# A hybrid decoder layer on eight cores: the order of the first splits in the feed-forward network, and which queue brings the first operands

## The chip, the cores and the metric

The kernel runs on the 8 cores of one Trainium2 chip. Each core runs the same program on its own 128 tokens of the prompt and on one of the eight sample rows; the cores do not speak to each other. The time of a run is that of its slowest core, in device microseconds (us). Three runs of the kernel before took 279.94, 279.94 and 280.43 us, a median of 279.94 us.

## The reference

One layer of a decoder, for a prompt of 1024 tokens of width 1024 and for 8 single sample tokens with a state of their own. Everything is float32. Cut to what is computed:

```
hn = rmsnorm(x, g_mix)
proj = hn @ w_in                       # q, k, v, o (512 columns each), 8 gate columns, u (512 columns)
h, C1, n1, m1 = mlstm_chunkwise(q, k * dh**-0.5, v, i_pre, f_pre, C0, n0, m0, 128)
h_m = head_rmsnorm(h, g_head) * sigmoid(o)
p = (multiscale_pool(u_ext, pos0) @ w_pool) * pool_scale
x = x + concat(h_m, p) @ w_out
h2 = rmsnorm(x, g_ffn)
x = x + (silu(h2 @ w_gate) * (h2 @ w_up)) @ w_down      # inner width 2816 = 22 blocks of 128
y = rmsnorm(x, g_final)
```

It returns y for the prompt and for the samples, and the final states (C, n, m and the last 15 rows of u).

## The kernel before, in words

The instructions of each engine are written out by hand in one block per engine, and semaphores order them between engines. `STEPS` names the counters and what raises them; `at("name")` is the value to wait for. SyncE (SP) issues nearly all transfers, in the order of its block, and a transfer whose buffer is still in use makes SP wait, with all that stands behind it. ScalarE (ACT) issues a few of its own, on a second queue.

**Start.** A core needs k, v and the gates of all earlier tokens ("history", 7 tiles of 128 tokens, `HT`) and of its own tile. The weights for it, `w_kv`, come in 8 chunks of 128 channels (516 KB each). Chunk and tokens are each split into a high part and a low part, and a product is the sum of three matmuls (high by high, low by high, high by low): `kv_tokens`, line 1259. The first two history tiles go through all chunks together, channel block by channel block: for block 0, tile 0 and tile 1 take turns, high parts first. So the second matmul group already needs the first piece of tile 1. ACT makes the high parts (`hi`, line 610, multiplied by the norm's vector `g_mix`; `first_hi`, line 622), VectorE (DVE) the low parts of the weights (`lo`, line 788), GpSimd (POOL) those of the tokens (line 542). Until data is there TensorE (PE) runs `WARM_UP` matmuls on ones (line 1265, two passes each). SP's queue brings the first piece of history tile 0, the packed small vectors `vecs` (of which `g_mix` is one), the first piece of tile 1, weight chunk 1, and so on; ACT's queue brings weight chunk 0 in two halves. On ACT the order is: high part of tile 0's piece, of chunk 0 (two halves, after `vecs`), of tile 1's piece, of chunk 1.

**FFN.** There are 22 blocks f (`FT`). For each, PE multiplies the normed tokens with 128 columns of the gate and of the up weights (`plain`, line 1178, 32 passes in all), and later `down(f)` adds its product with 128 rows of `w_down` to the output: three matmul terms of two halves, line 1436. `down` needs the hidden values split (`hid_hi` on ACT line 762, `hid_lo` on DVE line 1148) and the block of `w_down` split (`wd_hi` on ACT line 743, `wd_lo` on DVE line 1104). PE's order is: gate and up of blocks 0, 1 and 2, then `down(0)`, `down(1)`, then gate and up of block 3, `down(2)`, and so on. Blocks 0 to 2 (`RAW_FROM`) use tokens that aren't divided by their norm yet; for these DVE multiplies the result with the reciprocal root (`gu`, line 1130), and ACT's sigmoid reads that (line 755). The root comes from ACT (line 748), its reciprocal from DVE (line 1122). ACT needs another function table for the root than for the sigmoid, so it loads a table before each of the two. For the sample row DVE multiplies each block of `w_down` with one hidden value and sums up (`sample_part`, lines 1112 and 1115). Before the change, blocks 0 and 1 of `w_down` are split ahead of the root and its reciprocal, and in the loop DVE runs for block f: `gu`, `prod`, `hid`, (for f = 0 the normed tokens `xn2n`, line 1144), `hid_lo`, `sample_part(f)`, split of `w_down` block f + 2.

The FFN's weights come in 66 chunks of 512 KB into 20 slots. A slot of gate or up weights is free when its matmuls are done, one of `w_down` when its `sample_part` is done (`chunk_used`):

```python
            f, part = divmod(j - J_GU, FFN_CHUNKS)
            return (gate_done, gu_done, s_prod)[part], f + 1
```

**End.** ACT scales the first half of the prompt's output, DVE the second; SP stores the second half, the first half, and the sample's output, and waits for all stores.

Of the kernel before, what the change touches and what calls it, by code (L numbers as in the profile page):

```python
# [21 lines left out]
ACT = mybir.ActivationFunctionType  # L22
ALU = mybir.AluOpType
# [23 lines left out]

VEC_COLS = (("g_mix", KT), ("g_ffn", KT), ("g_final", KT), ("g_head", H), ("pool_scale", G), ("b_tok", 2 * H),
            ("b_row", 1), ("m0", 1), ("n0", H), ("buf", G * BUF))
# [3 lines left out]
def spans(cols):  # L53
# [37 lines left out]
    "act_heads": "k_by_tok w_exp h_squared",  # L91
    "act_roots": "ffn_std roots_loaded y_squared*2 y_std s_y_sum y_first s_y_std",
    "dve_norm": "wg_scaled own_ssq wg_lo*2 own_rstd own_xn own_hn hist_rstd hist_coef std_out",
# [16 lines left out]
def trunk_program():  # L110
# [11 lines left out]
    vecs_d = inp("vecs", [P, NVEC])  # L122
    consts_d = inp("consts", [P, NCONST])
    w_kv_d = inp("w_kv", [KT, P, KV])
    w_g_d = inp("w_g", [P, KT, 2 * H])
# [29 lines left out]

    vecs = place("vecs_sb", [P, NVEC])
    consts = place("consts_sb", [P, NCONST])
    ones = place("ones", [P, P])
# [105 lines left out]
    x_total = place("x_total", [P, N])  # L264
    root = place("root", [P, 1])
    xn2n = place("xn2n", [P, KT, N])
# [20 lines left out]
    with ExitStack() as ctx:  # L287
# [16 lines left out]

        vecs_in, consts_in, x_own_in, wg_in, C_in = (sem(n) for n in ("vecs_in", "consts_in", "x_own_in", "wg_in", "C_in"))
# [4 lines left out]
        stored = sem("stored")  # L310
        rows_out, rows_in = sem("rows_written"), sem("rows_in")
# [88 lines left out]
        FIRST_MORE = {J_MORE: ((kv_done, HT + 1), (xh_lo, HT)), J_MORE + NMORE[0] + NMORE[1]: (at("outer_done"), (row_ssq, HT))}  # L400
        WARM_UP = 14
        GATES_AFTER = 4
# [9 lines left out]
        DOWN_FIRST = 2  # L412
        S_BEFORE = 4

        block = ctx.enter_context(nc.Block())

        @block.sync
        def _(sp):
# [47 lines left out]

            load_first(0, 0)
            sp.dma_start(vecs[:], vecs_d).then_inc(vecs_in, 16)
            load_first(1, 0)
            load_chunk(1)  # L470
# [6 lines left out]
            for j in range(4, J_Q):  # L477
                load_chunk(j)
            load_hist(2)
            sp.dma_start(wg_raw[:], w_g_d).then_inc(wg_in, 16)  # L480
            sp.dma_start(x_own[:], x_own_d).then_inc(x_own_in, 16)
# [30 lines left out]
            for j in range(J_POOL + NSLOT, NCH):  # L512
                if j == NCH - FFN_CHUNKS:
                    sp.wait_ge(*at("h_turned"))
                    sp.dma_start(g_tok[:], g_row_d).then_inc(g_tok_in, 16)
                load_chunk(j)
            sp.wait_ge(*at("y_second"))
            store(y_d[:, W:], y_tok[:, W:])
            sp.wait_ge(*at("y_first"))
            store(y_d[:, 0:W], y_tok[:, 0:W])  # L520
            sp.wait_ge(*at("s_y_out"))
            store(y_s_d, s_out[:, 2, :])
            sp.wait_ge(stored, n_out[0])
# [79 lines left out]
        def _(act):  # L603
            def hi(j):

                parts = (slice(0, W), slice(W, KV)) if j == 0 else (slice(0, KV),)
                for cols_ in parts:
                    if cols_ == parts[-1]:
                        act.wait_ge(*chunk_in(j))
                    act.activation(kv_hi[:, j, cols_], raw_chunk(j)[:, cols_], ACT.Copy, scale=vec("g_mix", j)).then_inc(w_hi, 1)  # L610

# [37 lines left out]
            for j in range(4, J_Q):  # L649
                hi(j)  # L650
            hist_hi(2)
            act.wait_ge(x_own_in, 16)
            act.activation(sq_own, x_own[:], ACT.Square).then_inc(ev["own_sq"], 1)
# [112 lines left out]
            act.activation(root[:], eps[:], ACT.Sqrt).then_inc(ev["roots_loaded"], 1)  # L766
            for i in range(2):
# [11 lines left out]
            act.wait_ge(*at("s_y_ssq"))  # L779
            act.activation(s_part[:, 1:2], ps[:, S_SSQ_BANK, 0:1], ACT.Sqrt, bias=eps[:], scale=1.0 / D).then_inc(ev["s_y_std"], 1)  # L780

        @block.vector
        def _(dve):
            def lo(j):

                for i, cols_ in enumerate((slice(0, W), slice(W, KV)) if j == 0 else (slice(0, KV),)):
                    dve.wait_ge(w_hi, i + 1 if j == 0 else j + 2)
                    dve.scalar_tensor_tensor(out=kv_lo[:, j, cols_], in0=raw_chunk(j)[:, cols_], scalar=vec("g_mix", j),  # L788
                                             in1=kv_hi[:, j, cols_].bitcast(F32), op0=ALU.mult, op1=ALU.subtract)\
                       .then_inc(w_lo, 1)  # L790
# [43 lines left out]

            dve.wait_ge(vecs_in, 16)
            lo(0)
            lo(1)
            for j in range(2, J_Q):
                lo(j)
            dve.wait_ge(wg_in, 16)  # L840
            dve.tensor_tensor(wg_f[:], wg_raw[:], along(vec("g_mix"), 2 * H), ALU.mult).then_inc(ev["wg_scaled"], 1)
            dve.wait_ge(*at("own_sq"))
# [14 lines left out]
            dve.wait_ge(*at("own_xn"))  # L857
            dve.tensor_tensor(hn[:], own_f[:], along(vec("g_mix"), E), ALU.mult).then_inc(ev["own_hn"], 1)
            hist_gates(2)
# [265 lines left out]
            for f in range(FT):  # L1125

                b, s = GU_BANK[f % 3], f % 2
                if f < RAW_FROM:
                    dve.wait_ge(gu_done, f + 1)
                    dve.tensor_tensor(gu[:, s], ps[:, b:b + 2, 0:N], across(rstd2[:], 2), ALU.mult).then_inc(gu_norm, 1)  # L1130
                    dve.wait_ge(gu_norm, f + 1)
                    dve.tensor_tensor(prod[:, s, :], gu[:, s, 0, :], gu[:, s, 1, :], ALU.mult).then_inc(gu_prod, 1)
                else:
                    dve.wait_ge(sig_done, f + 1)
                    dve.tensor_tensor(prod[:, s, :], ps[:, b, 0:N], sig[:, s, :], ALU.mult).then_inc(gu_prod, 1)
                dve.wait_ge(gu_prod, f + 1)
                if f < RAW_FROM:
                    dve.wait_ge(sig_done, f + 1)
                    dve.tensor_tensor(hid[:, f % 3, :], prod[:, s, :], sig[:, s, :], ALU.mult).then_inc(hid_done, 1)
                else:  # L1140
                    dve.wait_ge(gu_done, f + 1)
                    dve.tensor_tensor(hid[:, f % 3, :], ps[:, b + 1, 0:N], prod[:, s, :], ALU.mult).then_inc(hid_done, 1)  # L1142
                if f == 0:
                    dve.tensor_tensor(xn2n[:], xn2[:], across(rstd2[:], KT), ALU.mult).then_inc(ev["x_normed"], 1)
                dve.wait_ge(hid_high, f + 1)
                if f >= 3:
                    dve.wait_ge(down_done, f - 2)
                dve.tensor_tensor(hid_lo[:, f % 3, :], hid[:, f % 3, CHUNK], hid_hi[:, f % 3, :].bitcast(F32), ALU.subtract)\  # L1148
# [445 lines left out]
```

## Time and profile before

| | |
|---|---|
| runs (median, lowest, highest) | 279.94, 279.94, 280.43 us |
| the profiled execution, its own time | 279.44 us |
| its span, slowest core (core 6) | 277.9 us |
| spans of the 8 cores | 274.2 to 277.9 us |
| busy on core 6: PE, weight loads | 267.8 us (96%), 249.8 us (90%) |
| DVE, ACT, POOL | 141.5 us (51%), 91.6 us (33%), 36.7 us (13%) |
| moved by DMA | 60.89 MB, mean 219 GB/s |

The span goes from a core's first to its last instruction; the execution's own time is 1.54 us longer than the longest span. Busy time of PE is modelled and pipelined: 96% says that PE has nearly always something in hand, not that it works at full rate. The granted clock of a stretch is given as a share of 2.4 GHz: 1.00 is that level, 0.50 is 1.2 GHz.

### The profile page before, as it was taken

What the parts mean: (1) busy time and instruction counts of PE and PEld (TensorE: products, weight loads), DVE (VectorE), ACT (ScalarE), POOL (GpSimd) and SP (SyncE); (2) the same over time, 40 slices, a digit from 0 to 9 for tenths busy, and PEclk for the clock granted to TensorE, in tenths of its full rate; (3) what the DMA queues carried; (4) which work ended last, traced back from release to release, by engine and by line L of the source; (5) the groups of instructions that cost most, each with busy time, mean ns of one, the idle gap of its engine ahead of it and who ended that gap; (6) DMA issues with size and microseconds to landing.
All of it is one profiled execution on the core that took longest, in us unless ns stands there. A gap on an engine that the chain in (4) does not pass through costs nothing.

```text
span 277.9 us, 5457 instructions; the slowest of 8 cores (274.2 to 277.9 us)
## 1 busy us (share of the span) xinstructions
PE 267.8 (96%) x1925; PEld 249.8 (90%) x1925; DVE 141.5 (51%) x263; ACT 91.6 (33%) x172; POOL 36.7 (13%) x38
## 2 busy tenths in 40 slices
PE   7799999999999999999999997999999999999993
PEld 7599999999999889999999995999999999999992
DVE  0365537642240466063742458756656566575622
ACT  3476328032341110001315462424224242342223
POOL 2353037240000043104112100000000000000000
PEclk9999999999999999999999997999999999999999
DMA  6999557100497009999999999999999999991002
GB/s 140 285 344 338 202 154 233 71 1 0 123 303 254 2 2 222 234 316 317 319 349 192 46 179 359 336 342 333 335 310 332 319 346 333 344 319 51 1 2 76
DMA packets 19395, 60.89 MB, mean 219 GB/s; under 512 B 3620, under 2 KB 4136, under 8 KB 19368
## 3 DMA queue, kind: packets, MB, share of 16 engines
q1 hardware_dynamic: 18928, 59.48, 71.3%
q10 hardware_dynamic: 440, 1.06, 2.2%
q8 instruction: 16, 0.26, 0.4%
q14 instruction: 11, 0.09, 0.1%
HBM read 59.41 MB, written 1.12 MB: 218 GB/s over the span
## 4 chain that ended last, share of the span: by engine, by line
PE 89%; DMA 3%; DVE 3%; ACT 2%; issue 1%; SPq 0%; DVEq 0%; ACTq 0%
PE ps L1178 34%; PE ps L1259 31%; PE ps L1436 11%; PE ps L1398 5%; DMA ring<-w_kv 3%; PE ps L1329 2%; PE ps L1445 1%; DVE kv_lo L788 0%; ACT L755 0%; ACT L748 0%; DVE wd_lo L1104 0%; ACT kv_hi L610 0%; ACT xn2n L769 0%; DVE rstd L1122 0%; PE ps L1187 0%
## 5 line engine op out<-in xcount | busy, mean ns | idle before, releaser
L1259 PE MATMUL ps<-kv_hi,xh_mov 128*128 128x512 f32 x336 | 62.5, 321 | 1.5 <-ACT kv_hi L610 1.1
L1259 PEld LDWEIGHTS ps<-kv_hi,xh_mov 128*128 128x128 f32 x336 | 51.8, 188 | 6.9 <-issue 2.1
L1178 PEld LDWEIGHTS ps<-xn2n,more 128*128 128x128 f32 x368 | 43.9, 194 | 1.1
L1178 PE MATMUL ps<-xn2n,more 128*128 128x129 f32 x368 | 43.9, 277 | 0.0
L1259 PE MATMUL ps<-kv_lo,xh_mov 128*128 128x512 f32 x168 | 35.5, 320 | 0.2 <-DVE kv_lo L788 0.2
L1259 PEld LDWEIGHTS ps<-kv_lo,xh_mov 128*128 128x128 f32 x168 | 27.7, 188 | 2.8 <-issue 0.4
L1178 PEld LDWEIGHTS ps<-xn2n,ring 128*128 128x128 f32 x240 | 28.0, 191 | 0.6
L1178 PE MATMUL ps<-xn2n,ring 128*128 128x129 f32 x240 | 28.1, 274 | 0.0
L762 ACT ACTIVATE hid_hi<-hid 128x128 fp32r<-128x128 f32 x22 | 6.8, 311 | 38.8 <-DVE hid L1142 37.2
L536 POOL TENSOR_TENSOR xh_mov<-xh_raw,xh_mov 128x1024 fp32r<-128x1024 f32 (+1 forms) x7 | 15.9, 2277 | 22.8 <-ACT xh_mov L617 22.8
L788 DVE SCALAR_TENSOR_TENSOR kv_lo<-ring,vecs_sb,kv_hi 128x1032 fp32r<-128x1032 f32 (+2 forms) x9 | 10.7, 1210 | 14.4 <-ACT kv_hi L610 14.4
L1436 PE MATMUL ps<-wd_hi,hid_hi 128*128 128x512 f32 x44 | 15.8, 435 | 2.1 <-DVE hid_lo L1148 2.1
L1178 PE MATMUL ps<-hn,ring 128*128 128x129 f32 (+1 forms) x128 | 16.3, 283 | 0.0
L1178 PEld LDWEIGHTS ps<-hn,ring 128*128 128x128 f32 x128 | 15.4, 191 | 0.3 <-issue 0.2
L1104 DVE TENSOR_TENSOR wd_lo<-more,wd_hi 128x1024 fp32r<-128x1024 f32 x12 | 14.7, 1224 | 1.5 <-ACT wd_hi L743 1.5
L815 DVE COPY ghist<-ps 128x8 f32<-128x8 f32 x7 | 1.2, 167 | 27.9 <-PE ps L1259 27.9
L1115 DVE SCALAR_TENSOR_TENSOR acc_s<-more,hid,acc_s 128x1024 f32<-128x1024 f32 x12 | 15.3, 1278 | 0.0
L743 ACT ACTIVATE wd_hi<-more 128x1024 fp32r<-128x1024 f32 x12 | 12.7, 1054 | 5.6 <-PE ps L1436 5.6
L1436 PE MATMUL ps<-wd_lo,hid_hi 128*128 128x512 f32 x44 | 14.3, 404 | 0.0
L1436 PE MATMUL ps<-wd_hi,hid_lo 128*128 128x512 f32 x44 | 14.3, 403 | 0.0
L1142 DVE TENSOR_TENSOR hid<-ps,prod 128x129 f32<-128x129 f32 x19 | 5.6, 293 | 17.1 <-PE ps L1178 17.1
L631 ACT ACTIVATE k_hist<-ps 128x512 f32<-128x512 f32 x7 | 4.2, 595 | 30.5 <-PE ps L1259 30.5
(257 smaller groups left out, 371.2 us busy)
## 6 DMA issues: line engine op xcount, KB each, us to landing
more<-w_gu SPq DMA_DIRECT2D x24, 512.0 KB, 17.4
ring<-w_gu SPq DMA_DIRECT2D x20, 512.0 KB, 17.2
more<-w_down SPq DMA_DIRECT2D x12, 512.0 KB, 17.9
ring<-w_down SPq DMA_DIRECT2D x10, 512.0 KB, 17.7
ring<-w_quo SPq DMA_DIRECT2D x8, 512.0 KB, 10.2
ring<-w_kv SPq DMA_DIRECT2D x7, 516.0 KB, 10.4
more<-w_out SPq DMA_DIRECT2D x7, 512.0 KB, 10.6
xh_raw<-x_hist SPq DMA_DIRECT2D x5, 512.0 KB, 6.6
```

The lines of the kernel that those rows point to most:

```text
L536: pool.tensor_tensor(xh_mov[j % 3][:, 1, ks], xh_raw[:, j % 3, ks], xh_mov[j % 3][:, 0, ks].bitcast(F32), ALU.subtract).then_inc(xh_lo, 1)
L743: act.activation(wd_hi[:, f % 3, :], raw_chunk(j_down(f)), ACT.Copy).then_inc(wd_high, 1)
L762: act.activation(hid_hi[:, f % 3, :], hid[:, f % 3, CHUNK], ACT.Copy).then_inc(hid_high, 1)
L788: dve.scalar_tensor_tensor(out=kv_lo[:, j, cols_], in0=raw_chunk(j)[:, cols_], scalar=vec("g_mix", j), in1=kv_hi[:, j, cols_].bitcast(F32) ...
L1104: dve.tensor_tensor(wd_lo[:, f % 3, :], raw_chunk(j_down(f)), wd_hi[:, f % 3, :].bitcast(F32), ALU.subtract)\
L1115: ins = dve.scalar_tensor_tensor(out=acc_s[:], in0=raw_chunk(j_down(f)), scalar=h_s, in1=acc_s[:], op0=ALU.mult, op1=ALU.add)
L1142: dve.tensor_tensor(hid[:, f % 3, :], ps[:, b + 1, 0:N], prod[:, s, :], ALU.mult).then_inc(hid_done, 1)
L1178: ins = pe.matmul(out, w[:, i, :], mov(k), start=begin and i == 0, stop=end and i == len(ks) - 1)
L1259: ins = pe.matmul(out, tokens(j, x, k), c(w[:, k]), start=first and head, stop=last and w is kv_lo)
L1329: ins = pe.matmul(nv[:, h // 2, h % 2, :], k_hist[:, j, h * P:(h + 1) * P], v_hist[:, j, h, :], start=j == 0, stop=j == HT - 1)
L1398: ins = pe.matmul(ps[:, OUT_BANK[n], 0:N], w[:, k, :], mix[:, k, :], start=begin and k == ks[0], stop=end and k == ks[-1])
L1436: ins = pe.matmul(ps[:, Y_BANK + i, :], h[:, f % 3, :], w[:, f % 3, i * W:(i + 1) * W], start=first, stop=last)
```

## The change

Five edits:

1. `g_mix` leaves the packed `vecs` and becomes a small input of its own (128 rows of 32 bytes). ACT's queue brings it first, then the first pieces of history tiles 0 and 1. SP's queue begins with the two halves of weight chunk 0 and then weight chunk 1; `vecs` is moved behind the last history tile that is loaded early.
2. 11 warm-up matmuls in place of 14.
3. In the FFN ACT loads the root's table between the high parts of `w_down` blocks 0 and 1 (by a root of one column), and the sigmoid's table right behind the root (by a sigmoid of one column).
4. In the FFN's loop block f of DVE and ACT splits `w_down` block f + 1, none at f = 0, and ahead of the sample's work. The sample's work of the first blocks is put off: none at f = 0 and 1, blocks 0, 1, 2 at f = 2, 3, 4, blocks 3 and 4 at f = 5, block 5 at f = 6, blocks 6 and 7 at f = 7.
5. At the end SP stores the first half before the second, and ACT stores the sample's output from its own queue.

```diff
-        WARM_UP = 14
+        WARM_UP = 11
+        SAMPLE_IN = {0: (), 1: (), 2: (0,), 3: (1,), 4: (2,), 5: (3, 4), 6: (5,), 7: (6, 7)}
...
-            load_first(0, 0)
-            sp.dma_start(vecs[:], vecs_d).then_inc(vecs_in, 16)
-            load_first(1, 0)
+            sp.dma_start(raw_chunk(0)[:, 0:W], w_kv_d[0, :, 0:W]).then_inc(half_in, 16)
+            sp.dma_start(raw_chunk(0)[:, W:KV], w_kv_d[0, :, W:KV]).then_inc(ring_in[0], 16)
             load_chunk(1)
             load_first(0, 1)
             load_first(1, 1)
...
             load_hist(2)
+            sp.dma_start(vecs[:], vecs_d).then_inc(vecs_in, 16)
             sp.dma_start(wg_raw[:], w_g_d).then_inc(wg_in, 16)
...
+            sp.wait_ge(*at("y_first"))
+            store(y_d[:, 0:W], y_tok[:, 0:W])
             sp.wait_ge(*at("y_second"))
             store(y_d[:, W:], y_tok[:, W:])
-            sp.wait_ge(*at("y_first"))
-            store(y_d[:, 0:W], y_tok[:, 0:W])
-            sp.wait_ge(*at("s_y_out"))
-            store(y_s_d, s_out[:, 2, :])
+            sp.wait_ge(sample_stored, 16)
...
-            act.dma_start(raw_chunk(0)[:, 0:W], w_kv_d[0, :, 0:W]).then_inc(half_in, 16)
-            act.dma_start(raw_chunk(0)[:, W:KV], w_kv_d[0, :, W:KV]).then_inc(ring_in[0], 16)
+            act.dma_start(g_mix_c[:], g_mix_d).then_inc(g_mix_in, 16)
+            for j in range(2):
+                act.dma_start(xh_raw[:, j, slice(*FIRST_K[0])], x_hist_d[j, :, slice(*FIRST_K[0])]).then_inc(first_in[j][0], 16)
...
             first_hi(0, 0)
-            act.wait_ge(vecs_in, 16)
+            act.wait_ge(g_mix_in, 16)
...
             wd_high_part(0)
+            act.activation(root[:, 0:1], eps[:], ACT.Sqrt).then_inc(ev["norm_loaded"], 1)
             wd_high_part(1)
             act.wait_ge(*at("ffn_ssq"))
             act.activation(rstd2[:], ps[:, 6, 0:N], ACT.Sqrt, bias=eps[:], scale=1.0 / D).then_inc(ev["ffn_std"], 1)
+            act.activation(root[:, 1:2], eps[:], ACT.Sigmoid).then_inc(ev["sig_loaded"], 1)
...
-                if f + 2 < FT:
-                    wd_high_part(f + 2)
+                if 1 <= f < FT - 1:
+                    wd_high_part(f + 1)
...
+            act.wait_ge(*at("s_y_out"))
+            act.dma_start(y_s_d, s_out[:, 2, :]).then_inc(sample_stored, 16)
...
-                sample_part(f)
-                if f + 2 < FT:
-                    wd_low_part(f + 2)
+                if 1 <= f < FT - 1:
+                    wd_low_part(f + 1)
+                for i in SAMPLE_IN.get(f, (f,)):
+                    sample_part(i)
```

What is left out reads `g_mix_c` where `vec("g_mix")` stood, waits for `vecs_in` where other parts of `vecs` are first read, and packs the inputs.

## Rows read from the trace of the kernel before

**Rows 1.** Spans and mean granted clock, two of the eight cores.

```profile
core 5: 277.2 us, clock 0.997
core 6: 277.9 us, clock 0.992
```

**Rows 2.** Page, the chain that ended last, share of the span by engine.

```profile
PE 89%; DMA 3%; DVE 3%; ACT 2%; issue 1%; SPq 0%; DVEq 0%; ACTq 0%
```

**Rows 3.** Waits of PE: us in total, times, longest, of core 6.

```profile
PE ps L1436 <- DVE hid_lo L1148: 2.1, 1, 2.1
```

**Rows 4.** Chain that ended last, core 6: start us, us, what.

```profile
170.26 2.44 PE ps L1436 x6
172.70 4.35 PE ps L1178 x32
```

**Rows 5.** The same chain on core 5.

```profile
171.32 1.62 PE ps L1436 x6
172.94 3.57 PE ps L1178 x32
176.52 1.38 PE ps L1436 x6
```

**Rows 6.** Busy time by stretch, core 6; third from the end the granted clock.

```profile
172.00:174.00 2.00, 2.00 (x9) 1.83 (x8) 1.27 (x4) 0.68 (x3) 0.00 (x0) 0.50 1.04 354
```

**Rows 7.** Timeline of core 6, FFN's start: start us, us, engine, line, operation.

```profile
156.36 1.99 ACT L743 ACTIVATE wd_hi<-ring 128x1024 fp32r<-128x1024 f32 x2
157.50 2.36 DVE L1104 TENSOR_TENSOR wd_lo<-ring,wd_hi 128x1024 fp32r<-128x1024 f32 x2 [1.75 <-ACT wd_hi L743]
...
160.75 0.37 ACT L748 ACTIVATE rstd<-ps,eps 128x129 f32<-128x129 f32 x1
161.22 0.97 DVE L1122 RECIPROCAL rstd<-rstd 128x129 f32<-128x129 f32 x1 [1.36 <-ACT rstd L748]
162.36 0.43 DVE L1130 TENSOR_TENSOR gu<-ps,rstd 128x258 f32<-128x258 f32 x1 [0.17 <-DVE rstd L1122]
162.87 1.28 ACT L755 ACT_TABLE_LOAD   x1 [1.75 <-DVE gu L1130]
...
164.16 0.31 ACT L755 ACTIVATE sig<-gu 128x129 f32<-128x129 f32 x1
...
164.57 0.30 DVE L1139 TENSOR_TENSOR hid<-prod,sig 128x129 f32<-128x129 f32 x1 [1.39 <-ACT sig L755]
164.78 1.23 DVE L1144 TENSOR_TENSOR xn2n<-xn,rstd 128x1032 f32<-128x1032 f32 x1
...
166.57 0.70 PE L1436 MATMUL ps<-wd_hi,hid_hi 128*128 128x512 f32 x2
...
167.93 0.42 DVE L1130 TENSOR_TENSOR gu<-ps,rstd 128x258 f32<-128x258 f32 x1
```

**Rows 8.** Page, GB/s moved in 40 slices of 6.95 us, core 6.

```profile
GB/s 140 285 344 338 202 154 233 71 1 0 123 303 254 2 2 222 234 316 317 319 349 192 46 179 359 336 342 333 335 310 332 319 346 333 344 319 51 1 2 76
```

**Rows 9.** First transfers of core 5: queue, count, size, us from issue to landing.

```profile
ring<-w_kv ACTq DMA_DIRECT2D x1, 260.0 KB, 5.9
...
xh_raw<-x_hist SPq DMA_DIRECT2D x1, 128.0 KB, 3.9
vecs_sb<-vecs SPq DMA_DIRECT2D x1, 53.0 KB, 5.5
...
ring<-w_kv SPq DMA_DIRECT2D x1, 516.0 KB, 9.5
...
xh_raw<-x_hist SPq DMA_DIRECT2D x1, 128.0 KB, 7.0
```

**Rows 10.** Timeline of PE, core 5: first matmuls with weight chunk 1.

```profile
13.30 1.19 PE L1259 MATMUL ps<-kv_hi,xh_mov 128*128 128x512 f32 x6 [1.11 <-ACT kv_hi L610]
```

**Rows 11.** Timeline of core 6, last issues of SP.

```profile
274.49 0.82 SPq L464 DMA_DIRECT2D y<-y_tok  x2
...
275.40 0.40 SPq L464 DMA_DIRECT2D y_s<-s_out  x1
```

More of the change, by code:

```diff
@@ L45 @@
 KSCALE = float(P) ** -0.5
-VEC_COLS = (("g_mix", KT), ("g_ffn", KT), ("g_final", KT), ("g_head", H), ("pool_scale", G), ("b_tok", 2 * H),
+VEC_COLS = (("g_ffn", KT), ("g_final", KT), ("g_head", H), ("pool_scale", G), ("b_tok", 2 * H),
             ("b_row", 1), ("m0", 1), ("n0", H), ("buf", G * BUF))
@@ L91 @@
     "act_heads": "k_by_tok w_exp h_squared",
-    "act_roots": "ffn_std roots_loaded y_squared*2 y_std s_y_sum y_first s_y_std",
+    "act_roots": "norm_loaded ffn_std sig_loaded roots_loaded y_squared*2 y_std s_y_sum y_first s_y_std",
     "dve_norm": "wg_scaled own_ssq wg_lo*2 own_rstd own_xn own_hn hist_rstd hist_coef std_out",
@@ L123, in trunk_program @@
     consts_d = inp("consts", [P, NCONST])
+    g_mix_d = inp("g_mix_cols", [P, KT])
     w_kv_d = inp("w_kv", [KT, P, KV])
@@ L156, in trunk_program @@
     vecs = place("vecs_sb", [P, NVEC])
+    g_mix_c = place("g_mix_c", [P, KT])
     consts = place("consts_sb", [P, NCONST])
@@ L264, in trunk_program @@
     x_total = place("x_total", [P, N])
-    root = place("root", [P, 1])
+    root = place("root", [P, 3])
     xn2n = place("xn2n", [P, KT, N])
@@ L303, in at @@
             return ev[name], step_value[name][nth - 1]
-        vecs_in, consts_in, x_own_in, wg_in, C_in = (sem(n) for n in ("vecs_in", "consts_in", "x_own_in", "wg_in", "C_in"))
+        g_mix_in, vecs_in, consts_in, x_own_in, wg_in, C_in = (sem(n) for n in ("g_mix_in", "vecs_in", "consts_in", "x_own_in", "wg_in", "C_in"))
         xh_in = [sem(f"xh_in{i}") for i in range(3)]
@@ L309, in trunk_program @@
         half_in = sem("half_in")
-        stored = sem("stored")
+        stored, sample_stored = sem("stored"), sem("sample_stored")
         rows_out, rows_in = sem("rows_written"), sem("rows_in")
@@ L609, in hi @@
                         act.wait_ge(*chunk_in(j))
-                    act.activation(kv_hi[:, j, cols_], raw_chunk(j)[:, cols_], ACT.Copy, scale=vec("g_mix", j)).then_inc(w_hi, 1)
+                    act.activation(kv_hi[:, j, cols_], raw_chunk(j)[:, cols_], ACT.Copy, scale=g_mix_c[:, j:j + 1]).then_inc(w_hi, 1)
             def hist_hi(j):
@@ L651, in _ @@
             hist_hi(2)
+            act.wait_ge(vecs_in, 16)
             act.wait_ge(x_own_in, 16)
@@ L762, in _ @@
                 act.activation(hid_hi[:, f % 3, :], hid[:, f % 3, CHUNK], ACT.Copy).then_inc(hid_high, 1)
-                if f + 2 < FT:
-                    wd_high_part(f + 2)
-            act.activation(root[:], eps[:], ACT.Sqrt).then_inc(ev["roots_loaded"], 1)
+                if 1 <= f < FT - 1:
+                    wd_high_part(f + 1)
+            act.activation(root[:, 2:3], eps[:], ACT.Sqrt).then_inc(ev["roots_loaded"], 1)
             for i in range(2):
@@ L787, in lo @@
                     dve.wait_ge(w_hi, i + 1 if j == 0 else j + 2)
-                    dve.scalar_tensor_tensor(out=kv_lo[:, j, cols_], in0=raw_chunk(j)[:, cols_], scalar=vec("g_mix", j),
+                    dve.scalar_tensor_tensor(out=kv_lo[:, j, cols_], in0=raw_chunk(j)[:, cols_], scalar=g_mix_c[:, j:j + 1],
                                              in1=kv_hi[:, j, cols_].bitcast(F32), op0=ALU.mult, op1=ALU.subtract)\
@@ L833, in sample_product @@
                 ins.then_inc(s_added, 1)
-            dve.wait_ge(vecs_in, 16)
+            dve.wait_ge(g_mix_in, 16)
             lo(0)
@@ L839, in _ @@
                 lo(j)
+            dve.wait_ge(vecs_in, 16)
             dve.wait_ge(wg_in, 16)
-            dve.tensor_tensor(wg_f[:], wg_raw[:], along(vec("g_mix"), 2 * H), ALU.mult).then_inc(ev["wg_scaled"], 1)
+            dve.tensor_tensor(wg_f[:], wg_raw[:], along(g_mix_c[:], 2 * H), ALU.mult).then_inc(ev["wg_scaled"], 1)
             dve.wait_ge(*at("own_sq"))
@@ L857, in _ @@
             dve.wait_ge(*at("own_xn"))
-            dve.tensor_tensor(hn[:], own_f[:], along(vec("g_mix"), E), ALU.mult).then_inc(ev["own_hn"], 1)
+            dve.tensor_tensor(hn[:], own_f[:], along(g_mix_c[:], E), ALU.mult).then_inc(ev["own_hn"], 1)
             hist_gates(2)
@@ L1519 @@
                                 w[:, 4 * W + H:u_at]], axis=1).reshape(KT, P, KV),
+        "g_mix_cols": np.ascontiguousarray(by_channel(g_mix[0])),
         "w_g": np.ascontiguousarray(w[:, 4 * W:u_at].reshape(KT, P, 2 * H).transpose(1, 0, 2)),
@@ L1550 @@
         vec_parts = {
-            "g_mix": by_channel(g_mix[0]), "g_ffn": by_channel(g_ffn[0]), "g_final": by_channel(g_final),
+            "g_ffn": by_channel(g_ffn[0]), "g_final": by_channel(g_final),
             "g_head": by_channel(g_head[0]), "pool_scale": by_channel(pool_scale[0]),
```

## The prediction

> **What bounds the kernel now.** First the spans of the cores: the time is that of the slowest, core 6 at 277.9 us with core 5 at 277.2 right behind, so a gain counts only if both get it [rows 1]. Next the shares of the chain that ended last: 89% of it is PE, and only 3% each are DMA and DVE [rows 2]. So PE's own work sets the time, and what can be won is where PE has nothing to do or runs slowly. The waits of PE name one large place: 2.1 us, once, for the low half of the hidden values in line 1436, at `down(1)` [rows 3]. The chain there shows what follows. On core 5 the six matmuls of `down(1)` take 1.62 and block 3 takes 3.57, where a later `down` takes 1.38 [rows 5]; on core 6 they take 2.44 and 4.35 [rows 4], and the granted clock reads 0.50, the lower level of 1.2 GHz, at 172 to 174 us [rows 6]. PE had stood idle right before. So on core 6 the wait costs a second time. The other place is the start: PE on core 5 waits 1.11 us for weight chunk 1 before its second channel block at 13.30 [rows 10].
>
> The profiled execution took 279.44 us, 1.54 over its longest span; the median of the runs, 279.94, is 0.50 above it.
>
> **FFN, edits 3 and 4: how long the wait is.** On core 6 `down(0)` starts at 166.57 [rows 7] and needs 1.38 for six matmuls [rows 5], so PE is free at 167.95. `down(1)` starts at 170.26 [rows 4]: 2.31 us later. It also takes 1.62 and not 1.38 because it starts from standstill [rows 5], 0.24 more. Together 2.55 us on each core. Core 6 loses a further (2.44 - 1.62) + (4.35 - 3.57) = 1.60 us at the lower clock [rows 4, 5].
>
> **Does it go?** I set the new order on core 6's times [rows 7]. Two high parts take 1.99, so one takes 1.0: the first ends at 157.4. The root's table load now stands there; a load takes 1.28 (the sigmoid's row; there are two such loads, both moved), to 158.7, and its one-column root some 0.2 to 0.37 (the wide root takes 0.37), to 159.0. The second high part ends at 160.0, DVE's low part of it (2.36 for two) runs 160.1 to 161.3. The root itself moves from 160.75 to about 160.0, but the reciprocal stands behind that low part on DVE and starts at 161.3, before 161.22: the first load's move gains nothing. `gu` of block 0 stays at 162.4. Now the second load counts: it runs from 160.4 to 161.7, under the low part and the reciprocal, with its one-column sigmoid to 162.0. So the sigmoid starts right behind `gu`, at 162.9 and not 164.16, and `hid` of block 0 at 163.3 and not 164.57. `xn2n` follows 0.2 later and takes 1.23, to 164.8; the low half of `hid`, about 0.3, ends at 165.1. There DVE had the sample's product and one more low part (1.18, from 2.36 for two); both are gone from block 0. `gu` of block 1 starts at 165.0 to 165.1, not 167.93. From `gu` of block 1 to `down(1)` it took 170.26 - 167.93 = 2.33, and nothing in that stretch changes: `down(1)` could start at 167.4. PE is free at 167.95. The wait is gone, with some 0.5 us to spare. Nothing else of PE's is late: block 3 needs `xn2n`, done at 164.8, and the low half of block 2 comes one DVE round (some 4 us) behind block 1's, while PE spends 1.4 + 3.6 in between. I take 2.55 on every core, and 1.60 more on core 6. The bounds: if 0.5 us is mis-sized by a whole table load, a wait of 0.8 stays and with it the slow restart (gain 1.5); at best the whole 4.15.
>
> **What is put off.** The sample's products end with the same number. At f = 5 and 7 DVE runs two of them, some 1.2 more than now in one block; PE asks for that low half only after the next gate and up (3.57), so it hides. But their end also frees a slot: the product of block 0 ended ahead of `gu` of block 1, by 167.9, and now stands two blocks of 4.95 (1.38 + 3.57) later while all of them come some 3 earlier, so SP issues the next weights some 6 to 7 us later. What covers that: transfers fill up early and stop in slice 36, near 250 us, while PE multiplies until 271 [rows 8]. Cost nothing; without that cover, each us of late weights would be one of PE.
>
> **Start, edits 1 and 2.** Core 5's transfers show how two queues share [rows 9]. Issues on a queue follow each other by some 0.4 us (two stores: 0.82 [rows 11]). SP's second transfer (`vecs`, 53 KB, 5.5) and ACT's second (260 KB, 5.9) land together; SP's third (128 KB, 7.0 after an issue 0.4 later) lands after both though it is half as large; chunk 1, SP's fourth, 9.5 after its own. So the queues take turns, transfer against transfer. Ahead of chunk 1 were 128 + 53 + 128 KB on its queue and 516 on the other; now 516 on its own and 260 on the other: 49 KB less of 1341, and an issue 0.4 earlier. Its landing, near 11.9, moves by 0 to -0.5. The first pieces, though, are now second and third on ACT's queue beside the larger weights. Tile 0's piece landed 3.9 after the first issue and would land with the second pair, up to 2 us later; tile 1's shares its turn with chunk 1 and lands between now (near 9) and chunk 1 itself. `g_mix` comes in the first pair, so the wait for `vecs` is gone, about 2 us earlier than now. The two roughly cancel for the first matmul. The second channel block then starts at 13.30 or a little earlier where chunk 1 alone sets it, later where tile 1's piece does. Bounds for the slowest core: -1.3 (chunk 1 lands at once with its issue and the wait of 1.11 goes, rounded up) and +2.2 (below). I take 0, nearest to the row that bounds it now [rows 10].
>
> Three warm-ups fewer move nothing if PE waits for data behind them anyway. `vecs` goes ahead of the own tokens, 53 KB at some 300 GB/s [rows 8], 0.2 us on transfers that PE needs only after the third history tile. Cost nothing; without cover 0.2.
>
> The Trainium skill says the same of queues as rows 9 ("DMA: Bandwidth & Descriptors", section "Queues, rings and completion order": an engine goes round the queues that have work, a packet at a time), and in its section "Issuing engines are not separate DMA queues" that a second queue only saves issue time. By that rule the start would gain only the 0.4 of the earlier issue, and could lose what the first rival says.
>
> **End, edit 5.** SP issued two stores from 274.49 (0.82) and the sample's from 275.40 (0.40) [rows 11]. The last leaves SP's queue. If it set the end, up to 0.49 is won; if the two large stores did, nothing. I take 0.25.
>
> **Sum.** Core 5: 277.2 - 2.55 - 0.25 = 274.4. Core 6: 277.9 - 2.55 - 1.60 - 0.25 = 273.5. The slowest is now core 5, and the change of the maximum is -3.5, not core 6's -4.4. With 1.54 it gives 275.9 on the profiled execution's scale, 276.4 on the median's. I take 276.2, as part of the 0.50 between them may be such slow-clock stretches.
>
> **Rivals.**
>
> *The first pieces come late.* Tile 1's piece lands with chunk 1, at 11.9 on core 5. Then ACT takes 0.4 for its high part, and PE has 15 of block 0's 18 matmuls still to do. Six take 1.19 with their fill [rows 10], so 15 take 2.4 to 3.0: block 1 starts at 14.8 to 15.5 and not 13.30, a loss of 1.5 to 2.2. The pairs in rows 9 speak for it; against it, the small transfer of a pair landed before the large one each time. Time 277.7 to 278.4; with one stretch at the lower clock, 1.6 as on core 6, up to 280.0.
>
> *The start gains.* Chunk 1 and the pieces land a us earlier: 275.2. For it: 49 KB and small rows fewer. Against it: the bytes are nearly the same.
>
> *The new order is late on DVE.* If ACT's loads take longer in the midst of copies, half of the wait stays: gain 1.0 to 1.5, time 277.4. For it: only 0.5 us to spare. This is also the case in which the change does not do what it says.
>
> *Slower than before.* PE stands idle between 11 warm-ups and tile 1's late piece, long enough that the clock falls to 1.2 GHz for block 0 and again for block 1: 2.2 + 1.6 + 1.6 = 5.4 against the 2.8 won, 281.6 on core 5. It decides where block 1 starts after 16.8 on the slowest core (277.9 - 274.4 = 3.5 past 13.30). For it: core 6 lost its clock after one wait of 2.3. Against it: core 5 waited 2.3 there and 1.11 at 13.30 and kept it.
>
> **How the numbers follow.** Forecast 0.56, its own range 275.4 to 277.0; late pieces 0.20; a gain at the start 0.10; late on DVE 0.08; slower 0.06. The range 274.9 to 278.5 leaves out the slow end of the first rival, the last, and the tails. A measurement here can tell 0.2% (0.56 us) from no change: faster is the forecast, the gain, the late order and three quarters of the late pieces, 0.88; within 0.2% 0.05; slower 0.07.
>
> **What would show it.** PE's wait for `hid_lo` in line 1436 gone on all cores; `down(0)` and `down(1)` back to back at 1.38 each; no granted clock below 1.00 near them; the sigmoid's load ended before `gu`. At the start: tile 1's first piece against chunk 1, and when block 1 begins on the slowest core. Wrong would be a wait of PE for weights after 190 us, a start later than 15 us, or a `down(1)` that still waits.

## The result, and the profile after

The changed kernel takes 278.44 us (median of 18 runs, 277.87 to 279.50); the kernel before, on the same chips, 279.78 (18 runs). The ratio is 0.995, with a 95% interval of 0.9931 to 0.9968. It is faster, by 1.3 us and not by the 3.5 of the forecast. (In some executions on these chips one die runs at a lower clock all through; the times and ratios below leave these out, and of two experiments only one run each is left.)

The profiled execution took 278.44 us, 1.54 over its longest span. The spans, four of the eight cores (compare [rows 1]):

```profile
core 0: 276.9 us, clock 0.987
core 1: 276.7 us, clock 0.981
...
core 3: 274.6 us, clock 0.990
...
core 7: 275.6 us, clock 0.996
```

Before, the mean clock was 0.992 to 0.999 on all cores; now seven of the eight have 0.981 to 0.990. The chain that ended last, on core 0, from the FFN's second half on (start us, us, what); it answers to [rows 4, 5]:

```profile
169.91 2.77 PE ps L1446 x12
172.69 3.57 PE ps L1188 x32
176.26 1.37 PE ps L1446 x6
```

`down(0)` and `down(1)` are one piece of 12 matmuls with nothing between them: 2.77 is twice 1.38. So the FFN came out as forecast. The timeline of core 0 shows by what (start us, us, engine, line, operation; it answers to [rows 7]):

```profile
164.82 0.20 ACT L754 ACTIVATE root<-eps 128x1 f32<-128x1 f32 x1
165.62 0.43 DVE L1139 TENSOR_TENSOR gu<-ps,rstd 128x258 f32<-128x258 f32 x1 [0.17 <-DVE rstd L1131]
...
168.18 0.42 DVE L1139 TENSOR_TENSOR gu<-ps,rstd 128x258 f32<-128x258 f32 x1
...
169.97 0.29 DVE L1157 TENSOR_TENSOR hid_lo<-hid,hid_hi 128x128 fp32r<-128x128 f32 x1 [0.51 <-ACT hid_hi L768]
```

The sigmoid's table is in before `gu` of block 0; `gu` of block 1 follows 2.56 behind it, where it was 167.93 - 162.36 = 5.57; and the low half of block 1 is done at 170.26, some 0.9 before PE begins `down(1)` at 171.14.

The loss is at the other end. The start of the same chain, and PE's timeline there:

```profile
1.06 0.41 ACTq L635
1.48 0.04 issue
1.51 0.45 ACTq L637
1.96 0.03 issue
1.99 8.96 DMA xh_raw<-x_hist
```

```profile
9.56 0.47 PE L1269 MATMUL ps<-kv_hi,xh_mov 128*128 128x512 f32 x1 [3.08 <-ACT kv_hi L612]
10.18 0.77 PE L1269 MATMUL ps<-kv_hi,xh_mov 128*128 128x260 f32 x2 [0.15 <-ACT kv_hi L612]
11.59 2.92 PE L1269 MATMUL ps<-kv_hi,xh_mov 128*128 128x512 f32 x9 [0.64 <-ACT xh_mov L624]
14.31 1.93 PE L1269 MATMUL ps<-kv_lo,xh_mov 128*128 128x512 f32 x6
16.03 1.51 PE L1269 MATMUL ps<-kv_hi,xh_mov 128*128 128x512 f32 x6
```

Tile 1's first piece, third on ACT's queue, lands 8.96 after its issue, at 10.95, and the second channel block begins at 16.03, not at 13.30 [rows 10]. Over all cores it begins at 13.98 to 16.03 (before: 10.23 to 13.71). The first transfers of core 0 (queue, size, us from issue to landing; x2 is a median over both tiles, 6.8 and 9.0), beside [rows 9]:

```profile
ring<-w_kv SPq DMA_DIRECT2D x1, 516.0 KB, 8.8
ring<-w_kv SPq DMA_DIRECT2D x1, 260.0 KB, 6.6
ring<-w_kv SPq DMA_DIRECT2D x1, 256.0 KB, 3.2
xh_raw<-x_hist ACTq DMA_DIRECT2D x2, 128.0 KB, 7.9
...
g_mix_c<-g_mix_cols ACTq DMA_DIRECT2D x1, 4.0 KB, 3.4
```

The two queues land in step: the first transfers at 4.3 (SP, 256 KB) and 4.5 (ACT, 4 KB), the second at 8.1 (260 KB) and 8.3 (tile 0's 128 KB), the third at 10.7 (chunk 1, 516 KB) and 10.95 (tile 1's 128 KB). On all eight cores each transfer of ACT's queue lands 0.2 to 1.1 behind the one in the same place of SP's, whatever the two sizes are.

And in that stretch the granted clock is at its lower level, a spell as it is called below (third from the end):

```profile
10.00:15.00 5.00, 4.21 (x15) 3.57 (x15) 2.23 (x3) 3.06 (x6) 2.79 (x3) 0.51 0.97 306
```

So the books close between core 5 before, by which the forecast's sum went, and core 0, the slowest after. Core 5 took 277.2; from the second channel block to the end it took 277.2 - 13.30 = 263.9, and core 0 takes 276.9 - 16.03 = 260.9, 3.0 less; the block begins 2.7 later; together 276.9.

### The profile page after: what moved, and what is told of

Its sections match the earlier page's. It is cut to its first block, busy times and chain, and to the rows that moved or that the text cites. A ratio compares the mean times of both kernels' runs of the same rounds, so it can differ in the third digit from the quotient of the medians.

```text
span 276.9 us, 5451 instructions; the slowest of 8 cores (274.6 to 276.9 us)
## 1 busy us (share of the span) xinstructions
PE 267.0 (96%) x1919; PEld 249.6 (90%) x1919; DVE 141.6 (51%) x263; ACT 88.8 (32%) x174; POOL 36.6 (13%) x38
## 4 chain that ended last, share of the span: by engine, by line
PE 94%; DMA 3%; ACT 1%; DVE 0%; issue 0%; ACTq 0%; DVEq 0%
PE ps L1188 37%; PE ps L1269 34%; PE ps L1446 11%; PE ps L1408 5%; DMA xh_raw<-x_hist 3%; PE ps L1339 2%; PE ps L1455 1%; ACT xn2n L775 0%; PE ps L1197 0%; PE ps L1397 0%; PE ps L1366 0%; PE ps L1358 0%; PE ps L1346 0%; PE ps L1357 0%; PE ps L1370 0%
## 5 line engine op out<-in xcount | busy, mean ns | idle before, releaser
L1269 PE MATMUL ps<-kv_hi,xh_mov 128*128 128x512 f32 x336 | 64.4, 328 | 3.9 <-ACT kv_hi L612 3.2
L1269 PEld LDWEIGHTS ps<-kv_hi,xh_mov 128*128 128x128 f32 x336 | 53.5, 195 | 9.7 <-issue 4.7
L1188 PEld LDWEIGHTS ps<-xn2n,more 128*128 128x128 f32 x368 | 43.0, 191 | 1.0
L1188 PE MATMUL ps<-xn2n,more 128*128 128x129 f32 x368 | 43.1, 274 | 0.0
L1269 PE MATMUL ps<-kv_lo,xh_mov 128*128 128x512 f32 x168 | 36.2, 326 | 0.0
L1269 PEld LDWEIGHTS ps<-kv_lo,xh_mov 128*128 128x128 f32 x168 | 28.5, 193 | 2.5
L796 DVE SCALAR_TENSOR_TENSOR kv_lo<-ring,g_mix_c,kv_hi 128x1032 fp32r<-128x1032 f32 (+2 forms) x9 | 10.5, 1173 | 17.4 <-ACT kv_hi L612 17.4
L1113 DVE TENSOR_TENSOR wd_lo<-ring,wd_hi 128x1024 fp32r<-128x1024 f32 x10 | 12.3, 1226 | 8.2 <-ACT wd_hi L747 8.2
L1188 PE MATMUL ps<-hn,ring 128*128 128x129 f32 (+1 forms) x128 | 16.1, 283 | 0.0
L1124 DVE SCALAR_TENSOR_TENSOR acc_s<-more,hid,acc_s 128x1024 f32<-128x1024 f32 x12 | 15.3, 1278 | 0.1
L1446 PE MATMUL ps<-wd_hi,hid_lo 128*128 128x512 f32 x44 | 13.8, 392 | 0.0
L1157 DVE TENSOR_TENSOR hid_lo<-hid,hid_hi 128x128 fp32r<-128x128 f32 x22 | 6.4, 292 | 13.2 <-ACT hid_hi L768 12.6
## 6 DMA issues: line engine op xcount, KB each, us to landing
more<-w_gu SPq DMA_DIRECT2D x24, 512.0 KB, 16.1
```

What stands on the lines that cost most here:

```text
L1113: dve.tensor_tensor(wd_lo[:, f % 3, :], raw_chunk(j_down(f)), wd_hi[:, f % 3, :].bitcast(F32), ALU.subtract)\
L1124: ins = dve.scalar_tensor_tensor(out=acc_s[:], in0=raw_chunk(j_down(f)), scalar=h_s, in1=acc_s[:], op0=ALU.mult, op1=ALU.add)
L1188: ins = pe.matmul(out, w[:, i, :], mov(k), start=begin and i == 0, stop=end and i == len(ks) - 1)
L1269: ins = pe.matmul(out, tokens(j, x, k), c(w[:, k]), start=first and head, stop=last and w is kv_lo)
L1446: ins = pe.matmul(ps[:, Y_BANK + i, :], h[:, f % 3, :], w[:, f % 3, i * W:(i + 1) * W], start=first, stop=last)
```

## The experiments

**The old start with the new FFN and end.** Edits 3, 4 and 5 alone, `load_first` and `vecs` as before, 14 warm-ups.

> The kernel before with edits 3, 4 and 5 alone (FFN and end); the start is the old one. Theory (the start lost what the FFN won: the changed kernel's second channel block begins at 14.8 to 16.0 us on its cores, the old one at 10.2 to 13.7): 276.3 us, 3.3 to 3.6 under the kernel before of the same call, second block again at 10 to 14 us. Rival (the gain was lost later, in the FFN's late weights or at the end): no better than the changed kernel, 278.4.

276.55 us, ratio 0.988 (0.9843 to 0.9918); second channel block at 11.3 to 14.0, spans 272.9 to 274.7. That is the forecast's case, a start that neither wins nor loses, 0.3 over its 276.2. Without edits 1 and 2 the change is 1.9 us better than with them.

**The new start alone.** Edits 1 and 2, run twice.

> Edits 1 and 2 alone: the changed start, with the FFN and the end of the kernel before. Theory: slower than before by the later second block, 15 to 16 us on the slowest core against 13.5: 281.5 us, +1.5 to +2.5; PE's wait of 2.1 us at down(1) is there again. Rival (the start is not what lost): 279.8, within 0.5 of before.

> The kernel before with edits 1 and 2 alone: mixer norm's vector and the first history pieces on ScalarE's queue, the weight halves first on SyncE's, 11 warm-ups; FFN and end as before. Theory (the start loses what the FFN wins): the changed kernel has its second channel block at 14.0 to 16.0 us, the kernel before at 10.2 to 13.7; on the slowest cores that is 1.5 to 3 us, so 279.9 + 1.5 to 3 = 281.4 to 283 us, and the second block at 14 to 16 us on every core. Rival (the start is level, as forecast, and the gain of the FFN is smaller than it looks in the chain): 279.5 to 280.2 us.

283.38 and 282.18 us; the kernel before took 279.39 to 281.94 beside the first, 279.9 in the middle, and 279.32 to 282.19 beside the second, 280.5 in the middle. The second block starts at 13.8 to 16.1 in the two profiles, with clock 0.50 on nearly all cores. The size of this loss rests on two runs; its sign agrees with the experiment before. Start against start, over all profiles: with the old one (the kernel before, this section's first run and the two on the FFN's edits below) the latest core begins its second block at 13.7 to 15.3, and 8 of 32 cores show a spell; with the new one (the changed kernel and these two) it begins at 16.0 to 16.1, and 22 of 24 cores show one.

**More warm-ups.** The changed kernel with

```
-        WARM_UP = 11
+        WARM_UP = 24
```

> The changed kernel with 24 warm-up matmuls in place of 11: PE is kept busy until the first pieces are there, and nothing else differs. Theory A (of the loss at the start some 1.6 us is the clock at 1.2 GHz after PE's idle time): granted clock 1.00 from 10 us on, second block at 13.7 to 14.5, 277.0 us, 1.4 under the changed kernel. Theory B (the pieces' late landing alone sets it): clock or not, 278.4.

278.68 us in the median of twelve runs (276.10 to 281.45), 0.9927 (0.9891 to 0.9963) without the two longest: no gain in time. But it parts the two costs, since the pieces land as late as in the changed kernel and three cores keep the clock. PE on core 5, which keeps it, and on core 6, which doesn't:

```profile
10.72 1.64 PE L1269 MATMUL ps<-kv_hi,xh_mov 128*128 128x512 f32 x9 [0.21 <-ACT xh_mov L624]
12.20 1.10 PE L1269 MATMUL ps<-kv_lo,xh_mov 128*128 128x512 f32 x6
13.13 1.12 PE L1269 MATMUL ps<-kv_hi,xh_mov 128*128 128x512 f32 x6
```

```profile
11.27 2.92 PE L1269 MATMUL ps<-kv_hi,xh_mov 128*128 128x512 f32 x9 [0.69 <-ACT xh_mov L624]
13.98 1.43 PE L1269 MATMUL ps<-kv_lo,xh_mov 128*128 128x512 f32 x6
15.25 1.10 PE L1269 MATMUL ps<-kv_hi,xh_mov 128*128 128x512 f32 x6
```

From the first of the same 15 matmuls to the next block it takes 15.25 - 11.27 = 3.98 and not 13.13 - 10.72 = 2.41: the spell at 1.2 GHz costs 1.6 here, and (16.03 - 11.59) - 2.41 = 2.0 on core 0 of the changed kernel. Cores with it end at 275.7 to 276.0 (core 6 later, see the last section), cores without at 272.9 to 274.0. The warm-ups bridge the first gap only; PE then does three matmuls and waits again for tile 1's piece (0.2 to 1.9 us).

**The pieces back on SP's queue**, with `g_mix` small and early, and the weight halves back on ACT's:

```
+            load_first(0, 0)
+            sp.dma_start(g_mix_c[:], g_mix_d).then_inc(g_mix_in, 16)
+            load_first(1, 0)
             load_chunk(1)
...
```

with 14 and with 11 warm-ups:

> The changed kernel with the first history pieces back on SP's queue and weight chunk 0 back on ACT's, 14 warm-ups, and the norm's vector as a small transfer where the packed vectors stood; the packed vectors stay late. Theory (the pieces' place on ACT's queue, in turn with larger weights, is the cause): first pieces land at 4 to 6 and 7 to 9 us, second block at 10 to 13.5, 276.1 us, a few tenths under the old start with the packed vectors. Rival (taking the vectors apart or putting the packed ones off costs by itself): over 277.

> The changed kernel with the first history pieces back on SyncE's queue, g_mix's small transfer where vecs was, the weight halves back on ScalarE's queue, and the 11 warm-ups of the change: the same as the run with 14 (276.4 us) but for three warm-ups. Theory (the warm-ups matter only where the pieces come late; with the old queues they ended behind the warm-ups in any case): 276.2 to 276.9 us, second channel block at 10.8 to 15.0 us as with 14. Rival (three warm-ups fewer open an idle stretch ahead of the first matmul and PE's clock reads 0.50 there on more cores): granted clock 0.50 between 8 and 14 us on five or more cores and 277.5 to 278.5 us.

276.43 us, 0.9863 (0.9823 to 0.9903), and 276.94, 0.9833 (0.9778 to 0.9888). That is 2.0 and 1.5 us better than the changed kernel, by the queues alone, since the second keeps all else as it is there, the late `vecs` too; three warm-ups fewer change nothing that these runs can tell. The second block begins at 10.8 to 15.0 (10 to 13.5 had been expected) and at 10.6 to 14.8; the latest in the first are the three cores whose second weight half landed last (6.8 to 7.4 us after its issue, 5.3 to 6.4 on the others), and these alone have a clock spell.

**The pieces ahead of `g_mix`.** The changed kernel with the three transfers of ACT's queue in another order, `g_mix` third:

```
-            act.dma_start(g_mix_c[:], g_mix_d).then_inc(g_mix_in, 16)
             for j in range(2):
                 act.dma_start(xh_raw[:, j, ...], ...).then_inc(first_in[j][0], 16)
+            act.dma_start(g_mix_c[:], g_mix_d).then_inc(g_mix_in, 16)
```

> The changed kernel with one edit: on ScalarE's queue the two first history pieces are issued ahead of g_mix and not behind it; the weight halves stay first on SyncE's. Theory (the pieces are late because they take turns with the larger weight halves, and for tile 1's with chunk 1, not because of the 4 KB ahead of them): tile 0's piece lands 0.5 to 1.5 us earlier, tile 1's at 6 to 10 us still, second channel block at 13.5 to 15.5 us, 277.8 to 278.4 us. Rival (the place in the queue is what counts): both pieces land by 5.5 us, second block at 11 to 13.5 us, 276.2 to 277 us.

279.84 us, 0.9976 (0.994 to 1.0013): both theories missed. The pieces came earlier, but every core now waited for 4 KB, and the second block begins at 14.9 to 17.8. Core 1, the transfers and PE:

```profile
ring<-w_kv SPq DMA_DIRECT2D x1, 516.0 KB, 9.3
...
xh_raw<-x_hist ACTq DMA_DIRECT2D x2, 128.0 KB, 5.1
ring<-w_kv SPq DMA_DIRECT2D x1, 256.0 KB, 3.1
...
g_mix_c<-g_mix_cols ACTq DMA_DIRECT2D x1, 4.0 KB, 9.8
```

```profile
12.76 3.77 PE L1269 MATMUL ps<-kv_hi,xh_mov 128*128 128x512 f32 x12 [6.50 <-ACT kv_hi L612]
```

`g_mix` took 7.4 to 9.8 in third place and 3.0 to 4.2 in first: on this queue the place counts and not the size, because of what stands beside it. In third place its 4 KB landed 0.2 to 0.9 behind chunk 1, third on SP's queue with 516 KB.

**Tile 1's piece alone back on SP's queue**, between the weight halves; the rest as changed, 11 warm-ups:

```
             sp.dma_start(raw_chunk(0)[:, 0:W], w_kv_d[0, :, 0:W]).then_inc(half_in, 16)
+            load_first(1, 0)
...
```

> The changed kernel with one edit: tile 1's first piece goes back to SyncE's queue, between the two weight halves; tile 0's stays second on ScalarE's queue behind g_mix, 11 warm-ups. Theory (the third place on ScalarE's queue is what makes tile 1's piece late: the transfer in that place, even the 4 KB of g_mix when it stood there, landed 7.4 to 9.8 us after its issue): tile 1's piece lands by 7 us after issue, tile 0's at 4.5 to 6.5, second channel block at 12 to 14.5 us, 276.4 to 277.3 us. Rival (the second place is as bad as the third, and the halves behind each other on one queue are what costs): second block at 14 to 16 us, 277.8 to 278.6 us.

277.04 us, 0.9883 (0.9841 to 0.9926), second block at 12.6 to 14.3: as the theory had it. Tile 0's piece, still second on ACT's queue but now beside tile 1's 128 KB and not beside 260 KB, landed 3.7 to 5.9 after its issue (4.9 to 7.6 in the changed kernel). So the third place, beside chunk 1, was most of the loss.

**One queue for all**, SP's: tile 0's piece, `g_mix`, first half, tile 1's piece, second half, chunk 1.

> The changed kernel with the whole start on SyncE's queue, in the order in which PE asks for it: tile 0's piece, g_mix, the first weight half, tile 1's piece, the second half, then chunk 1 as before; ScalarE's queue stays empty there, 14 warm-ups. Theory (what matters is which transfer takes turns with which, and one queue serves them in order): tile 0's piece lands by 4 us, the first half by 5.5, tile 1's piece by 6.5, the second half by 7.5; chunk 1 is issued 0.8 us later than with the halves on ScalarE's queue and lands 0 to 0.8 us later; second channel block at 11.5 to 14 us, 275.8 to 276.8 us. Rival (two queues bring more bytes in the first microseconds than one): the second half lands after 8 us, chunk 1 after 13, second block at 14 to 15.5 us, 277.5 to 278.4 us.

277.24 us, 0.9845 (0.9796 to 0.9895), second block at 11.7 to 14.4: 0.4 over the range, within what these runs tell from the two queues of 276.4. The second half landed 4.8 to 6.2 after its issue, so an empty second queue costs little here. With nothing beside it `g_mix`, in second place, landed 1.8 to 3.2 after its issue: its 4 KB in short rows are not slow by themselves.

**The FFN's two edits, each alone**, on the kernel before: the two early table loads, and the order of splits and sample products.

> The kernel before with edit 3 alone: the two early table loads in the FFN (a root after the first high part, a sigmoid behind the wide root). Start, order of the blocks and end as before. Theory (forecast's working: the sigmoid's load, 1.26, is what comes off the way to gu of block 1; the sample's product and the third low part stay in it): PE's wait for the low half of hid at down(1) falls from 2.1 to 0.7 to 1.0 us on every core, gain 1.2 to 1.4: 278.2 to 278.7 us. Rival (the loads are not on that way at all, as the next activation waits for its matmuls anyway): wait 1.9 to 2.1 us as before, 279.5 to 280.1 us.

> The kernel before with edit 4 alone: the low and high parts and the sample's products put off from the first blocks, table loads where they were. Theory (forecast's working: 167.93 - 165.05 = 2.9 earlier in all, 1.26 of it by the tables, so 1.6 by the order): PE's wait at down(1) falls from 2.1 to 0.4 to 0.6 us, gain 1.6 to 1.9: 277.8 to 278.4 us. Rival (the order does it all, and the tables are spare): no wait of PE at down(1), 276.9 to 277.5 us. With either, weights are not waited for after 190 us.

278.24 us, 0.9923 (0.9882 to 0.9964), and 277.73, 0.991 (0.9884 to 0.9937). PE's waits of core 4, in the first and in the second (us in total, times, longest):

```profile
PE ps L1438 <- DVE hid_lo L1150: 1.0, 1, 1.0
```

```profile
PE ps L1438 <- DVE hid_lo L1149: 0.3, 1, 0.3
```

All eight cores have these values. Of the 2.1 [rows 3] the tables take 1.1 and the order 1.8, and only both close it. In neither profile did the clock fall there on any core: the wait of 1.0 didn't cost a second time. (In the kernel before all eight cores waited 2.1 there, and three, cores 1, 2 and 6, lost the clock.)

**Fillers in the gap.** On the version with the pieces on SP's queue, warm-ups also behind PE's first matmul, where it waits for the second half:

```
+                            if j == 0 and k == 0 and head and part == 0:
+                                for _ in range(5):
+                                    pe.matmul(ps[:, 7, 0:P], ones[:], ones[:], start=True, stop=True)
```

with 16 warm-ups and 5 fillers, 11 and 3, 14 and 4:

> The version with the pieces on SyncE's queue (276.4 us), with 16 warm-ups in place of 14 and five more of them between the first matmul and the second, where PE waits for the second weight half. The ten or so us of data are the same. Theory (the spell at the granted clock 0.50, entered after PE stood idle in these two gaps, costs 1.6 to 2 us on the cores that have it): no core has a granted clock of 0.50 in 8 to 14 us (at most two of eight), second channel block at 11.5 to 13.3 us on all, and the slowest core falls by about a us: 275.2 to 276.0 us. Rival (the fillers only take the place of the wait, and the cores whose data is early are held up by as much as the others win): 276.2 to 277.2 us.

> The version with five fillers (278.3 us), with 11 warm-ups in place of 16 and three fillers in place of five: 14 in all, as many instructions on PE as the version without fillers (276.4 us), 14 matmul records fewer than with five. In the run with five, seven of eight cores ended at 271.3 to 273.6 with no granted clock of 0.50 at the start, and core 6 at 277.2, as PE stood 2.3 us at 166.4 between two matmuls of down(0) that wait for nothing, while a 16 KB transfer of the instruction queue took 2.8 us. Theory A (where that stall falls is set by how many instructions PE has behind it, so with the count of the version without fillers it is gone): no PE wait put down to issue above 1.1 us, slowest core 273.5 to 275, 275.3 to 276.5 us. Theory B (the stall comes of the time: an FFN that starts earlier meets its weights in flight, whatever the count): one core at 276 to 278 us in about half of the runs, 277.3 to 278.5 us.

> The same with 14 warm-ups and four fillers, 18 in all: six matmul records fewer than with five fillers, eight more than without. Theory A (count): between the two, some stall of up to 2 us on single cores, 276 to 277.8 us. Theory B (time): as with five fillers, 277.3 to 278.5 us. With either the granted clock reads 1.00 from 5 to 16 us on at least six of eight cores, which is what the fillers are for.

278.30 us in the median (twelve runs, 276.23 to 281.23), 276.40 (0.9855, 0.9804 to 0.9907) and 279.44 (six runs, 275.94 to 281.70; both theories had put it lower). The fillers do what they are for: with five, the clock is 1.00 on all cores at the start, the second block begins at 10.6 to 12.9, and seven cores end at 271.3 to 273.6. But the eighth, core 6, ends at 277.2, held up in the FFN. Its PE timeline:

```profile
165.95 0.47 PE L1449 MATMUL ps<-wd_hi,hid_hi 128*128 128x512 f32 x1
168.73 0.50 PE L1449 MATMUL ps<-wd_hi,hid_hi 128*128 128x512 f32 x1 [2.31 <-issue]
```

Between two matmuls of `down(0)` that wait for no semaphore PE stood 2.31 us, and the clock fell after it (0.76 as the mean of 168 to 175), so it paid twice. With 14 in all (11 and 3) no core of the profile shows such a stall, and the time is that of the version without fillers, not better. With 14 and 4, two cores of the profile have it again, and three of six runs took over 280 us.

## Why the prediction was wrong

*FFN, right.* The wait is gone on every core, no clock below 1.00 near it, `down(0)` and `down(1)` at 1.38 each, and each edit has its share: with the order alone, the sigmoid's load still in the way, the wait was 0.3 where 0.8 had been priced, since the time to spare was 0.9 and not 0.5. From the second block to the end 3.0 were won; 2.55 and 0.25 had been forecast. Second behind core 6 was in fact core 1 at 277.6, not core 5; it had lost its clock in the FFN as core 6 had, so the sum rightly goes by core 5.

*What is put off, right.* No wait of PE for weights stands in the FFN of the changed kernel; the chain's only DMA share is `xh_raw`, the start's.

*End, right.* The two large stores and the sample's are issued on two queues now, beside [rows 11]:

```profile
273.50 0.82 SPq L467 DMA_DIRECT2D y<-y_tok  x2
...
274.25 0.34 ACTq L788 DMA_DIRECT2D y_s<-s_out  x1
```

DVE's last result, `s_out`, ends at 274.18, and 2.7 later the span does; on core 6 before these were 274.99 and 2.9: 0.2 won, 0.25 forecast. No run has this edit alone.

*Start, wrong; this is the step that failed.* Its change was taken as 0, "nearest to the row that bounds it now", on the argument that a later first piece and an earlier `g_mix` "roughly cancel", with +2.2 as the worst case. It was +2.7. They didn't cancel: tile 0's piece landed at 8.3 on core 0 and not "up to 2 us later" than 5.0 (core 5 before), and that `g_mix` was there at 4.5 won nothing, as the piece became the last to come. And tile 1's piece, at 10.95, stood ahead of chunk 1 in what PE asks for, so [rows 10], which show chunk 1 as the bound, were the wrong row to stay near: the change had put another transfer in its place. With the clock kept, the second block of core 0 would have begun at some 16.03 - 2.0 = 14.0, 0.7 behind the core of [rows 10]; the other 2.0 are the clock, which this term left out. The prediction's own sign of being wrong, a start later than 15 us, is there on five of the eight cores.

The reading of [rows 9] was right, the queues take turns, transfer against transfer; it was not carried through. By it tile 1's piece, third on ACT's queue, lands with the third transfer of SP's, which is chunk 1. The rule of the Trainium skill that the prediction weighed ("DMA: Bandwidth & Descriptors", section "Queues, rings and completion order") agrees with this as far as it goes, as it has the queues take turns too; that here a turn was a whole transfer on either side is shown by the landings in step, with `g_mix` of 4 KB after 3.4 in first place beside 256 KB and up to 9.8 in third beside 516 KB.

The first rival had this mechanism, tile 1's piece landing with chunk 1, and gave it 0.20. Its 11.9 for the landing was a us late for core 0, and so was its start of 14.8 to 15.5 without a spell, where some 14.0 was measured; with a spell it would have said more than the 16.03. So 278.44 lies between its 278.4 without a spell and its 280.0 with one partly by luck. That 278.44 also lies inside the range of 274.9 to 278.5 is no credit to the forecast, as the range took in most of this rival. What had spoken against the rival, that the small transfer of a pair landed before the large one, was a misreading: in [rows 9] the small ones were all on SP's queue. In the changed kernel the small ones are on ACT's, and SP's land first in every pair.

The last rival's idle stretch between 11 warm-ups and tile 1's piece was real too, with one spell and not two, and so far from its 5.4. And the two chances were set apart, though the late piece is what makes PE idle: a chance for late pieces should have carried the clock with it.

*Warm-ups.* "Move nothing" holds for the time where the pieces are early (276.43 and 276.94). Where they are late, the warm-ups are cover for the clock, and 13 more of them kept it on three cores of eight.

## What to carry to other kernels

Before a first operand is moved to another queue, count its place there and look at what stands in the same place of the other queue: here the two took turns, transfer against transfer, each turn cost some 2 to 5 us beside 260 and 516 KB, even for 4 KB, and what counts is the piece that then comes last, not the one that bounds the old kernel. Where PE is made to wait, price the wait and the granted clock after it as one case. And read a start by the slowest of all cores and in several kernels: here it varied by 3.5 us from core to core before anything was changed, and by 5.0 in another run of the same start.

## What the runs showed of the hardware

The stall behind the fillers moves with the number of instructions that PE has run. It shows, each time as idle time that ends by "issue", on five more cores, while the other cores of the same profiles have none of over 0.5 us there; three of the five, with 24 warm-ups (core 6), with 14 and 4 (core 4), and with 11 warm-ups and the pieces on SP's queue (core 1):

```profile
170.42 0.60 PE L1188 MATMUL ps<-xn,more 128*128 128x129 f32 x4 [2.14 <-issue]
```

```profile
169.76 0.74 PE L1449 MATMUL ps<-wd_hi,hid_hi 128*128 128x512 f32 x2 [1.91 <-issue]
```

```profile
170.59 3.06 PE L1188 MATMUL ps<-xn2n,more 128*128 128x129 f32 x26 [0.96 <-issue]
```

A warm-up is two matmul records. Counted from the first of the 16 gate and up passes ahead of `down(0)`, the stall comes after 12 records where the start had 48, after 17 where it had 42 (five fillers), after 22 where it had 36, and after 34 where it had 22 (the last line, and 0.68 in the run with tile 1's piece moved): sums of 60, 59, 58 and 56, nearly one place in PE's program. Near it an instruction transfer is under way among the weights; on core 6 of the run with five fillers, from 164 to 165 us (queue, count, MB, share):

```profile
q8 instruction: 1, 0.02, 17.4%
```

The trace's records of these transfers go further. On each of the six cores an instruction transfer of 16 KB ended 1.3 to 1.6 us before PE went on (at 167.18 and 168.73 on core 6 with five fillers), and in each of the five profiles it ended later on the cores that stall than on all others (there by 164.50). So a late load of PE's instructions fits all of these closely, but no run took the load itself away, so as a cause it is not shown. What is shown is that a few instructions more at the start can put a stall of 2 us under a place in the FFN, 150 us later, where it costs the clock too.
